# Twelve shared buffers for gathered rows, and one-hot numbers made with their shares by single VectorE instructions

**Profile.** One profiled execution on the slowest core, in us unless ns is written; L12 is line 12 of the kernel. 1 busy time (PEld: TensorE's weight loads), 2 busy tenths in 40 slices (PEclk: granted clock), 3 DMA queues, 4 the chain that ended last, 5 costly groups with the idle time before them and its releaser, 6 DMA issues. The chain is left out here.

```text
span 2028.4 us, 22983 instructions
## 1 busy us (share of the span) xinstructions
PE 1674.4 (83%) x7298; PEld 1100.4 (54%) x7298; DVE 1515.9 (75%) x3202; ACT 600.4 (30%) x2064; POOL 1086.8 (54%) x943
## 2 busy tenths in 40 slices
PE   8998779899968866589764666779999999999990
PEld 6595436574536734289342356765456656655440
DVE  2388965567856799857878657769699998999667
ACT  1332552224621123010122015542045534452000
POOL 2036776556655344443444544336557776667752
PEclk9999999999988988695677695558999999999995
DMA  9889999999989997699877796438999999999995
GB/s 306 308 322 371 405 354 373 409 409 411 354 305 337 409 362 258 248 377 385 278 249 252 281 397 223 125 122 297 409 407 372 385 389 409 363 350 383 409 411 189
DMA packets 192352, 679.72 MB, mean 335 GB/s; under 512 B 22657, under 2 KB 27561, under 8 KB 192105
## 3 DMA queue, kind: packets, MB, share of 16 engines
q0 software_dynamic: 129856, 471.52, 62.3%
q1 hardware_dynamic: 62376, 206.75, 26.8%
HBM read 671.02 MB, written 7.75 MB: 335 GB/s over the span
## 5 line engine op out<-in xcount | busy, mean ns | idle before, releaser
L1968 POOL DMA_INDIRECT ubuf<-in_peer_u,idx x576 | 688.6, 1196 | 664.1 <-DVE hid_d L1844 310.6
L1844 DVE CUSTOM_DVE_ANT_0 ubuf<-ubuf,x 128x1024 f32<-128x1024 f32 x426 | 515.1, 1222 | 144.8 <-DMA ubuf<-in_peer_u,idx 125.3
L1968 POOL DMA_INDIRECT vbuf<-in_peer_v,idx x320 | 380.5, 1189 | 202.5 <-issue 77.7
L1147 PE MATMUL mixer<-wring,big 128*128 128x512 f32 x856 | 392.1, 612 | 0.0
L1147 PEld LDWEIGHTS mixer<-wring,big 128*128 128x128 f32 x856 | 164.0, 196 | 192.3 <-issue 192.3
L1457 ACT ACTIVATE bias<-bias 128x37 f32<-128x37 f32 (+1 forms) x768 | 190.4, 320 | 239.9 <-DVE bias L1920 229.3
L1085 PE MATMUL acc<-vbuf,diag 128*128 128x512 f32 x416 | 201.0, 618 | 19.6 <-DMA vbuf<-in_peer_v,idx 15.0
L1069 PE MATMUL mixer<-stage,wring 128*128 128x128 f32 x1280 | 163.4, 286 | 15.5 <-DMA wring<-in_w_pq 11.2
L1857 DVE SCALAR_TENSOR_TENSOR stage<-vbuf,coef,stage 128x1024 f32<-128x1024 f32 x128 | 164.3, 1284 | 14.3 <-DMA vbuf<-in_peer_v,idx 11.2
L1069 PEld LDWEIGHTS mixer<-stage,wring 128*128 128x128 f32 x1280 | 155.5, 200 | 27.4 <-DMA wring<-in_w_pq 12.5
L800 PE MATMUL mixer<-big,wring 128*128 128x128 f32 (+1 forms) x1056 | 150.1, 310 | 15.6 <-DMA wring<-in_w_qk 14.9
(11 more groups left out here) (298 smaller groups left out, 2191.2 us busy)
## 6 DMA issues: line engine op xcount, KB each, us to landing
wring<-in_peer_v SPq DMA_DIRECT2D x107, 512.0 KB
wring<-in_w_pq SPq DMA_DIRECT2D x80, 512.0 KB
wring<-in_w_qk SPq DMA_DIRECT2D x66, 512.0 KB
wring<-in_w_out SPq DMA_DIRECT2D x40, 512.0 KB
wring<-in_w_v SPq DMA_DIRECT2D x25, 512.0 KB
stage<-in_peer_v SPq DMA_DIRECT2D x21, 512.0 KB
ubuf<-in_peer_u,idx POOLq DMA_INDIRECT x576
vbuf<-in_peer_v,idx POOLq DMA_INDIRECT x320
```

Source lines behind the costliest of these rows:

```text
L1147: last = pe.matmul(acc_d[q][hf], big[:, home * DBLK + q * P:home * DBLK + (q + 1) * P], w[:, hf * 512:(hf + 1) * 512], start=False, stop=n ...
L1844: nc.vector.tensor_tensor_reduce(out=u, in0=u, in1=x, scale=1.0, scalar=0.0, op0=ALU.mult, op1=ALU.add, accum_out=h).then_inc(u_used, 1)
L1968: pool.indirect_dma_start(buf, None, a[table], bass.IndirectOffsetOnAxis(ap=idx[p][:, at:at + 1], axis=0)).then_inc(landed_, 16)
```

**Timings so far.**

| what | before |
|---|---|
| median time (3 runs) | 2030.0 us (2025.56 to 2035.14) |
| time of the profiled execution | 2030.45 us |
| span of the profile | 2028.4 us |
| PE (TensorE) busy | 1674.4 us, 83% |
| DVE (VectorE) busy | 1515.9 us, 75% |
| ACT (ScalarE) busy | 600.4 us, 30% |
| POOL (GpSimd) busy | 1086.8 us, 54% |
| ScalarE scaling (L1457), 768 times | 190.4 us busy, 320 ns each |
| moved by DMA | 679.72 MB, mean 335 GB/s |
| DVE and PE busy in 1200 to 1300 us | 70.94 and 60.53 us |
| DVE and PE busy in 1500 to 1600 us | 99.45 and 96.42 us |
| DVE and PE busy in 1700 to 1800 us | 99.86 and 96.92 us |
| granted TensorE clock, 1200 to 1300, 1500 to 1600 us | 0.54, 0.95 |

**Task.**

```python
hid = jnp.einsum('td,thkd->thk', xs, u_tab[eidx])           # u_tab, v_tab: 16384 x 1024
a = (g * jax.nn.gelu(hid, approximate=False)).astype(xs.dtype)
return jnp.einsum('thk,thkd->td', a, v_tab[eidx])
```

**Patch.** Two things. First, the 12 row buffers are planned together: a u row of a block with v rows still takes one of the first 6 and a v row one of the last 6, but a u row of blocks 1 and 2 takes whichever of all 12 comes free first by the planned order. Second, for the sweep's groups, VectorE now makes the narrower one-hot matrix by one `tensor_scalar` per token, compare and then multiply by the share, in place of one comparison of 4 tokens; ScalarE's 4 scalings per group are gone, and TensorE waits for VectorE directly. The groups' matmuls and copies stand one step earlier in the woven order.

```diff
-U_PLAN = ring_plan(range(JSLOTS), URING)
-V_PLAN = ring_plan(ROWS, VRING)
+
+
+def buffer_plan():
+
+    plan, free_at, last, had = {}, [0] * (URING + VRING), [None] * (URING + VRING), [0] * (URING + VRING)
+    for j in range(JSLOTS + V_AT):
+        jobs = [("u", j, range(URING) if has_row(j) else range(URING + VRING), U_LAG)] if j < JSLOTS else []
+        if j >= V_AT and has_row(j - V_AT):
+            jobs.append(("v", j - V_AT, range(URING, URING + VRING), V_LAG))
+        for table, k, allowed, lag in jobs:
+            b = min(allowed, key=lambda n: (free_at[n], n))
+            plan[table, k] = (b, last[b], had[b])
+            last[b], had[b], free_at[b] = (table, k), had[b] + 1, k + lag + 1
+    return plan
+
+
+BUFFERS = buffer_plan()
...
-S_LAG, G_LAG, OUT_LAG = 1, 3, 4
+G_LAG, OUT_LAG = 2, 3
...
-        u_buf = [ubuf[:, n, :] for n in range(URING)]
-        v_buf = [vbuf[:, n, :] for n in range(VRING)]
+        row_buf = [ubuf[:, n, :] for n in range(URING)] + [vbuf[:, n, :] for n in range(VRING)]
...
-                pe.wait_ge(hot_scaled, g_ + 1)
+                pe.wait_ge(hot_done, g_ + 1)
...
-            def scale(u):
-                g_, w = G_INDEX[u], CHUNKS[u[1]][1] - CHUNKS[u[1]][0]
-                act.wait_ge(hot_done, g_ + 1)
-                for t in range(TOK):
-                    cols = hot_i[g_ % HOTS][:, t * w:(t + 1) * w]
-                    last = nc.scalar.activation(cols, cols, ACT.Copy, scale=jig[:, 2, u[2] * TOK + t:u[2] * TOK + t + 1])
-                last.then_inc(hot_scaled, 1)
...
-                if S_LAG <= s < len(USERS) + S_LAG and USERS[s - S_LAG][0] == "g":
-                    scale(USERS[s - S_LAG])
...
-                    b, _, nth = U_PLAN[k]
-                    dve.wait_ge(u_in[b], 16 * (nth + 1))
-                    u, x = u_buf[b], x1[p][:, :]
+                    b, _, nth = BUFFERS["u", k]
+                    dve.wait_ge(rows_in[b], 16 * (nth + 1))
+                    u, x = row_buf[b], x1[p][:, :]
...
-                hi3 = hot_i[g_ % HOTS][:, 0:TOK * w].rearrange("p (t n) -> p t n", n=w)
-                nc.vector.tensor_tensor(hi3, jig[:, 0, t0:t0 + TOK].unsqueeze(2).broadcast_to([P, TOK, w]),
-                                        iota[:, lo:hi].unsqueeze(1).broadcast_to([P, TOK, w]), ALU.is_equal).then_inc(hot_done, 1)
+                for t in range(TOK):
+                    last = nc.vector.tensor_scalar(hot_i[g_ % HOTS][:, t * w:(t + 1) * w], iota[:, lo:hi], jig[:, 0, t0 + t:t0 + t + 1],
+                                                   jig[:, 2, t0 + t:t0 + t + 1], ALU.is_equal, ALU.mult)
+                last.then_inc(hot_done, 1)
...
-            b, before, _ = (U_PLAN if table == "peer_u" else V_PLAN)[k]
-            if table == "peer_u":
-                if (p, at) in PART_STARTS:
-                    pool.wait_ge(idx_done, part_at(p, at))
-                buf, landed_ = u_buf[b], u_in[b]
-                if before is not None:
-                    pool.wait_ge(u_used, before + 1)
+            b, before, _ = BUFFERS[table, k]
+            if table == "u" and (p, at) in PART_STARTS:
+                pool.wait_ge(idx_done, part_at(p, at))
+            if before is None:
+                if b >= URING:
+                    pool.wait_ge(qk_done, MATS + 2 + b - URING + 1)
+            elif before[0] == "u":
+                pool.wait_ge(u_used, before[1] + 1)
             else:
-                buf, landed_ = v_buf[b], v_in[b]
-                if before is not None:
-                    row_added(pool, before)
-                else:
-                    pool.wait_ge(qk_done, MATS + 2 + b + 1)
-            pool.indirect_dma_start(buf, None, a[table],
-                                    bass.IndirectOffsetOnAxis(ap=idx[p][:, at:at + 1], axis=0)).then_inc(landed_, 16)
+                row_added(pool, before[1])
+            pool.indirect_dma_start(row_buf[b], None, a["peer_" + table],
+                                    bass.IndirectOffsetOnAxis(ap=idx[p][:, at:at + 1], axis=0)).then_inc(rows_in[b], 16)
```

More of the change, by code:

```diff
@@ L571, in build @@
         held_in = sem("held_in")
-        u_in = [sem(f"u_in{n}") for n in range(URING)]
-        v_in = [sem(f"v_in{n}") for n in range(VRING)]
+        rows_in = [sem(f"rows_in{n}") for n in range(URING + VRING)]
         tile_in = [sem(f"tile_in{n}") for n in range(DRING_T)]
@@ L576, in build @@
         hot_done = sem("hot_done")
-        hot_scaled = sem("hot_scaled")
         bank_done = sem("bank_done")
@@ L1081, in j_tensor @@
                     pe.wait_ge(diag_done, n + 1)
-                    b, _, nth = V_PLAN[v]
-                    pe.wait_ge(v_in[b], 16 * (nth + 1))
+                    b, _, nth = BUFFERS["v", v]
+                    pe.wait_ge(rows_in[b], 16 * (nth + 1))
                     for hf in range(2):
                         last = pe.matmul(acc_p[hf], diags[D_PLAN[n][0]],
-                                         v_buf[b][:, hf * 512:(hf + 1) * 512], start=n == 0, stop=n + 1 == PE_COUNT[JSLOTS])
+                                         row_buf[b][:, hf * 512:(hf + 1) * 512], start=n == 0, stop=n + 1 == PE_COUNT[JSLOTS])
                     last.then_inc(vP_used, 1)
@@ L1854, in j_vector @@
                         dve.wait_ge(vD_used, n)
-                    b, _, nth = V_PLAN[v]
-                    dve.wait_ge(v_in[b], 16 * (nth + 1))
-                    nc.vector.scalar_tensor_tensor(y_rows[q], v_buf[b], coef[:, c:c + 1], y_rows[q], ALU.mult, ALU.add)\
+                    b, _, nth = BUFFERS["v", v]
+                    dve.wait_ge(rows_in[b], 16 * (nth + 1))
+                    nc.vector.scalar_tensor_tensor(y_rows[q], row_buf[b], coef[:, c:c + 1], y_rows[q], ALU.mult, ALU.add)\
                         .then_inc(vD_used, 1)
@@ L2054, in _ @@
                 if j < JSLOTS:
-                    gather(pool, "peer_u", j)
+                    gather(pool, "u", j)
                 if j >= V_AT and has_row(j - V_AT):
-                    gather(pool, "peer_v", j - V_AT)
+                    gather(pool, "v", j - V_AT)
         @block.tensor
```

**Estimate beforehand.** VectorE and TensorE together were taken to set the pace in blocks 1 and 2, VectorE alone in the sweep. The sum was 2030 - 60 (buffers) + 80 (sweep) = 2050 us, between 1985 and 2095; slower 0.53.

**Outcome.** The kernel now needs 2.2% more time.

The kernel after takes 2075.8 us (median of 10 runs, 2066.76 to 2093.11), beside 2032.57 us before on the same chips; the ratio is 1.0221, 95% interval 1.0185 to 1.0258. The profiled execution took 2082.36 us, some 7 us above the median, with a span of 2080.6 us, 52 us longer than before.

What follows compares the result with a forecast made beforehand.

Steps and rivals of the forecast that it cites:

- Four small instructions cost 0.63 us more a group in the sweep: Sweep, VectorE full: four instructions take 0.8 to 0.9 us instead of 0.22, 80 us over 128 groups, nearly all exposed.
- Relieving ScalarE of the scalings buys nothing in the sweep: Sweep: taking the scalings off ScalarE gains nothing, since ScalarE is not full there.
- The first chunk, at the start of the sweep's work, comes out about even: First chunk's 64 groups: VectorE idles, gains about 40 us of work; four 320 ns scalings leave each round trip; about even.
- Twelve buffers gain some 60 of the 80.6 us of waits for rows in blocks 1 and 2: Blocks 1 and 2: twice as many rows cross VectorE's search breaks, gaining some 60 of 80.6 us of waits.
- The strongest way to the other side: Sweep loses only 35 us, first chunk gains 20, blocks 1 and 2 give 80: about 1965 us; faster 0.33.
- the buffers' term: Blocks 1 and 2: the -60 us in the sum, gained from twelve row buffers.

**Why the prediction of 2050 us had the direction right and the size wrong.**

The main cause of the loss is VectorE's work in the sweep. For each group of four tokens the change replaces one comparison (0.22 us from its start to the next instruction's) by four `tensor_scalar` of 37 columns (0.84 us), and between the tiles of the sweep VectorE has no time to spare. From the first to the last group of the second chunk of i it was busy for 159.5 of 162.3 us before and for 197.2 of 197.8 us after. That stretch grew by 35.5 us, the one of the third chunk by 32.3 us. With the new one-hots alone the kernel took 2093.6 us beside 2030.5, with the new buffers alone 2010.6 us; +63 and -20 make the measured +43. With the one comparison put back and the multiplication by the share left out, the two stretches fell to 160.4 and 168.4 us and the kernel to 1963.9 us.

The forecast was the sum 2030 - 60 (buffers) + 80 (sweep). Point by point:

- **Four small instructions cost 0.63 us more a group in the sweep, 80 us, nearly all of it exposed: right.** They cost 0.62 us more, which for 128 groups is 79 us. VectorE's busy time in the two stretches rose by 75.6 us, of which 68 us show and 8 us went into its idle time; another 8 us appeared around them (101.2 us between chunks one and two for 96.9, and 4 us behind), which no run traces to the one-hots. That each instruction would step at about 0.2 us was partly luck: it was read from how long records of one and of 1024 columns last (214 and 812 ns), while a new one lasts 304 ns and its successor starts after 0.21 us.
- **Relieving ScalarE of the scalings buys nothing in the sweep: right.** With neither the scalings nor the small instructions, the two stretches took 160.4 and 168.4 us; with the new buffers alone, where ScalarE still scales, 160.3 and 169.9.
- **The first chunk, at the start of the sweep's work, comes out about even: off by 13 us.** It fell from 153.5 to 140.8 us. The round trip through ScalarE was worth more than I took: with the step on ScalarE gone and no work added to VectorE the stretch is 109.0 us. Part of that is that ScalarE, which works in order, no longer waits for new one-hots before it copies out an old product. With that wait left in, the new one-hots and no scaling, the stretch took 159.9 us, 19 us more than without the wait.
- **Twelve buffers gain some 60 of the 80.6 us of waits for rows in blocks 1 and 2: wrong, and this is the step that failed.** The term was -60 and measured -20, with the new buffers alone. The waits for rows did go, from 77.0 to 14.0 us. The stretch from slot 128 to 384 became only 20 us shorter, as VectorE's waits for TensorE rose from 74 to 124 us. I had named these waits, but left 20 of the 80.6 us for them and for the rows still to be moved, where some 60 were due. I counted a wait of VectorE as if its end were the end of the delay, while in this stretch VectorE and TensorE take turns. TensorE was no slower than before (busy 472.2 us for 471.7, clock 0.78 both times) and its waits for DMA did not grow (35.2 us for 41.1), so VectorE only came earlier to results that weren't ready. With the gathers of these blocks left out the stretch took 554.6 us, 104 us less than before: the rows cost more than the waits for them, as VectorE's waits for TensorE fell with them, to 57.9 us. What twelve buffers can take away is the waiting for rows, not their traffic.
- **The strongest way to the other side** was small instructions that step at 0.12 us, 20 us gained in the first chunk and all 80 us given back by the buffers. It measured 0.21 us, 13 us and 20 us.

With the buffers' term at -20, the first chunk at -13 and the sweep at about +76 the sum from 2030 us is 2073, and 2076 from the 2032.6 us measured beside it. The buffers' term was three times too large; the 13 us of the first chunk made up for a third of that error, which is luck. Without it the forecast would have been further off.

What stays open: up to slot 128 the profiles with the new buffers took 559 to 567 us and those without 554 to 560, although both plans of the buffers are the same up to slot 136. With one profile of each kernel this is not told from scatter. Between slots 128 and 384 kernels with the same program there also differ by up to 9 us, so the 20 us rest on the runs' times more than on that stretch.

**What to carry to other kernels.**

Moving work off an idle engine is worth only what that engine's place in a round trip costs: here the same change gained 13 us where VectorE waited for each group's round trip and lost 68 us where VectorE was full. That points to making it in the first stretch alone, but no run shows this to pay: the one that tried it left ScalarE a wait that it no longer needed, and took 2025.1 us beside 2010.6 with the buffers alone. Whoever takes work off an engine has to take out its waits for that work too. Several short instructions with pointer scalars are dear beside one long one with broadcast operands: four times 37 columns took almost four times as long as 148 columns at once. How much of that is their number and how much the pointer scalars, no run tells apart. A wait that more buffers remove should be counted only up to the next wait of the same stretch, above all where two engines take turns: 63 us of waits for rows went, and the kernel gained 20.

**What the runs showed of the hardware.**

- A `tensor_scalar` of float32 with two pointer scalars steps at 0.21 us for 37 columns and 0.22 us for 54 (four began at 1272.64 us and the next instruction at 1273.52 us), so between these widths the columns hardly count.
- In the first chunk TensorE was granted 0.50 of full speed, its level of 1.2 GHz, in every one of these kernels, even where it was recorded busy for 105.6 of 109.0 us. With no share made it is thus near its own limit there at this clock, and what that stretch would take at 2.4 GHz no run shows. The Trainium skill (TensorE: Matmul & The Clock Gate, part 1) says that the clock is throttled by default and that activity releases it; the stretch with 105.6 of 109.0 us busy stayed at the lower level all the same.
- With more waiting TensorE's granted clock fell as well: in the second chunk of the sweep TensorE waited for VectorE's one-hots for 21 us, its idle time rose from 5 to 22 us, and its clock went from 0.97 to 0.86.
- With indirect gathers and plain loads of weights in flight together (405 GB/s), TensorE idled for 8 of 40 us and its clock stood at 0.59 behind that; 256 matmuls of 64 columns took 46.3 us. Without the gathers they took 28.8 us at 0.98.
